# Delta-net inverse of a hybrid decoder layer: transposes moved from TensorE to VectorE

## The edit

Level 0 no longer comes from a TensorE turn. VectorE masks `k.k` (in PSUM, symmetric) to the neighbours of the diagonal, multiplies it per head by a new column of the table of scalars (minus beta times the exponential of a token's own log decay) and adds the identity: that is `T` at level 0. `U` is its transpose in blocks of 32x32, by VectorE, SBUF to SBUF. At levels 1 to 4 `T` is the block transpose of `U` by VectorE right behind the subtraction, in place of TensorE's four turns and the copy out of PSUM. TensorE loses the turns of level 0 (step 6) and those ahead of the products of levels 2 to 5; GpSimd loses level 0's masking and `T = I - A0`.

In the prologue, the first loads of the input projection wait for their own slots only, the low part of the modulated input is made by GpSimd, ScalarE makes one piece's high part ahead of the last group of tiles, and VectorE clears two tiles later than before.

```diff
             def pair_free(at, piece):
                 free = at.pieces_before(piece) - 6
                 if isinstance(free, int) and free <= 0:
-                    sp.wait_ge(sg["ada_used"], ADA_PARTS)
+                    sp.wait_ge(sg["ada_used"], ADA_PARTS - RAW // 2 + at.slot(piece, RAW) // 2 + 1)
...
 TensorE, delta_second
-                if s == 6:
-                    pe.wait_ge(sg["g_lev"], 6 * n + 1)
-                    for p in range(4):
-                        turn(R[2][:, p * P:(p + 1) * P], glev[:, 0, p, :], ident[:, :])
-                    for e in range(2):
-                        last = turn(R[4][0:NS, e * NS:(e + 1) * NS], glevs[:, 0, e, :], ident[0:NS, 0:NS])
-                    last.then_inc(sg["g_l1"], 1)
                 if s in PU:
                     l = PU.index(s) + 1
-                    pe.wait_ge(sg["g_lev"], 6 * n + l + 1)
+                    pe.wait_ge(sg["g_lev"], 5 * n + l)
                     if l == 1:
                         pe.wait_ge(sg["g_u1"], EARLIER + n + 1)
                     else:
                         pe.wait_ge(sg["g_unew"], 5 * n + l - 1)
-                    if l > 1:
-                        pe.wait_ge(sg["g_qkm"], EARLIER + n + 1)
-                        for p in range(4):
-                            turn(R[6][:, p * P:(p + 1) * P], gUi[:, p, :], ident[:, :])
...
 ScalarE, prologue
             for k in range(AHEAD):
                 split_hi(pos(S_BG), k - AHEAD)
+            split_hi(pos(S_BG), 0)
             a_out(ADA_BLOCKS // 2 - 1)
-            slab_hi(pos(S_BG), 0)
+            for k in range(1, 4):
+                split_hi(pos(S_BG), k)
...
 VectorE, prologue
-            nc.vector.memset(tab[:, :, :], 0.0)
-            for rows_ in (slice(NS, 2 * NS), slice(2 * NS, P)):
-                nc.vector.memset(xs[rows_, :], 0.0)
             dve.wait_ge(sg["c_exp"], 1)
...
                 ce[:, 2, 16:16 + P].rearrange("p (b k) -> p k b", k=KT), MUL).then_inc(sg["cs_made"], 1)
+            nc.vector.memset(tab[:, :, :], 0.0)
+            for rows_ in (slice(NS, 2 * NS), slice(2 * NS, P)):
+                nc.vector.memset(xs[rows_, :], 0.0)
...
-                    dve.wait_ge(sg["a_hi"], max(j - 1, 0))
+                    dve.wait_ge(sg["a_lo"], max(j - 1, 0))
                     steps[0] += 1
                     modulate(atmp[:, j % 2, :], R[2 + j % 4][:, 0:T], mods(KT + j), mods(j), ("pro_dve", steps[0]), "a_tmp")
-                    dve.wait_ge(sg["a_hi"], j + 1)
-                    tt_(alo[:, j, :], atmp[:, j % 2, :], ahi[:, j, :].bitcast(F32), SUB).then_inc(sg["a_lo"], 1)
...
 VectorE, the new column of the table
+                    stt(tab[0:m, :, 31 + a], bgT[0:m, a, 0:GH], -1.0, bge[0:m, a, :], MUL, MUL)
...
 VectorE, delta_prev (flip = nc.vector.transpose)
                 if s == 4:
...
                     last.then_inc(sg["g_a"], 1)
+                    dve.wait_ge(sg["g_w"], n)
+                    dve.wait_ge(sg["g_uts"], EARLIER + n)
+                    tt_(gUi[:, 0:2, :], R[6][:, :].rearrange("p (a k s) -> p a k s", a=2, k=2)[:, :, 0, :],
+                        levm[:, 0, :].unsqueeze(1).to_broadcast([P, 2, P]), MUL)
+                    tt_(gUs[0:NS, 0, :], R[5][0:NS, 128:160], levm[0:NS, 0, 0:NS], MUL).then_inc(sg["g_y"], 1)
...
                 if s == 5:
+                    dve.wait_ge(sg["g_y"], EARLIER + n + 1)
+                    dve.wait_ge(sg["g_ut"], 5 * n)
+                    for a in range(2):
+                        for e in range(2):
+                            stt(gT[:, 2 * a + e, :], gUi[:, a, :], gsc[:, e, 31 + a:32 + a], ident[:, :], MUL, ADD)
+                    for e in range(2):
+                        last = stt(gTs[:, e, :], gUs[0:NS, 0, :], gsc[0:NS, e, 33:34], ident[0:NS, 0:NS], MUL, ADD)
+                    last.then_inc(sg["g_t1"], 1)
+                    dve.wait_ge(sg["g_t1"], n + 1)
+                    flip(gUi[:, :, :].rearrange("p q s -> p (q s)"), gT[:, :, :].rearrange("p q s -> p (q s)"))
+                    flip(gUs[0:NS, :, :].rearrange("p e s -> p (e s)"), gTs[:, :, :].rearrange("p e s -> p (e s)")).then_inc(sg["g_u1"], 1)
                     silu_z(2 * n + 2, 1)
-                if s == 7:
-                    dve.wait_ge(sg["g_l1"], EARLIER + n + 1)
-                    tt_(gUi[:, :, :], ident[:, :].unsqueeze(1).to_broadcast([P, 4, P]), R[2][:, :].rearrange("p (q s) -> p q s", s=P), SUB)
...
-                if s in PU[1:]:
-                    l = PU.index(s) + 1
-                    dve.wait_ge(sg["g_pu"], 5 * n + l)
-                    dve.wait_ge(sg["g_tnew"], 4 * n + l - 2)
-                    copy(gT[:, :, :], R[6][:, :].rearrange("p (q s) -> p q s", s=P)).then_inc(sg["g_tnew"], 1)
                 if s in UT:
...
                     tt_(gUi[:, :, :], gUi[:, :, :], R[2][:, :].rearrange("p (q s) -> p q s", s=P), SUB).then_inc(sg["g_unew"], 1)
+                    if l < 5:
+                        dve.wait_ge(sg["g_unew"], 5 * n + l)
+                        flip(gT[:, :, :].rearrange("p q s -> p (q s)"), gUi[:, :, :].rearrange("p q s -> p (q s)")).then_inc(sg["g_tnew"], 1)
...
 GpSimd
+            for j in range(KT):
+                pool.wait_ge(sg["a_hi"], j + 1)
+                pool.wait_ge(sg["a_tmp"], j + 1)
+                pt(alo[:, j, :], atmp[:, j % 2, :], ahi[:, j, :].bitcast(F32), SUB).then_inc(sg["a_lo"], 1)
...
             def prev(n, between=None, cache=False):
-                level(n, 0)
                 level(n, 1)
-                pool.wait_ge(sg["g_lev"], 6 * n + 1)
-                pool.wait_ge(sg["g_tnew"], 4 * n)
-                pt(gT[:, :, :], ident[:, :].unsqueeze(1).to_broadcast([P, 4, P]), glev[:, 0], SUB)
-                pt(gTs[:, :, :], ident[0:NS, 0:NS].unsqueeze(1).to_broadcast([NS, 2, NS]), glevs[:, 0], SUB).then_inc(sg["g_t1"], 1)
                 level(n, 2)
```

More of the change, by code:

```diff
@@ L55 @@
 COUNTS_ON = {
-    "g_d": "h_turned", "g_kk": "h_ds", "g_l1": "h_ss", "g_uts": "h_o", "g_ss": "h_qexp", "g_ssln": "h_ln",
+    "g_d": "h_turned", "g_kk": "h_ds", "g_y": "h_ss", "g_uts": "h_o", "g_ss": "h_qexp", "g_ssln": "h_ln",
     "g_rs": "h_gexp", "g_qkt": "h_tok", "g_qpt": "h_sq", "g_ex": "h_ssln", "g_wcp": "h_rs", "g_ocp": "h_e",
@@ L224, in hybrid_layer @@
         pb = sb("pb", [P, 2, T])
-        tab = sb("tab", [P, GH, 31])
+        tab = sb("tab", [P, GH, 34])
         with ExitStack() as front:
@@ L239, in hybrid_layer @@
             bgs = sb("bgs", [P, 576])
+            bge = sb("bge", [P, 3, GH])
             with ExitStack() as part:
@@ L297, in hybrid_layer @@
             glev = sb("g_lev", [P, 2, 4, P])
-            glevs = sb("g_levs", [NS, 2, 2, NS])
             gQKm = sb("g_QKm", [P, 2, P])
@@ L308, in hybrid_layer @@
             gPUs = sb("g_PUs", [NS, 2, NS])
+            glevs = gPUs
             gQW = sb("g_QW", [P, 2, NB, 2, TS])
@@ L320, in hybrid_layer @@
             gn2 = sb("g_n2", [P, 2, T])
-            gsc = sb("g_sc", [P, 2, 31])
+            gsc = sb("g_sc", [P, 2, 34])
             gcw = sb("g_cw", [P, 4, 4])
@@ L772, in delta_second @@
                         for e in range(2):
-                            last = mm(R[5][0:NS, e * NS:(e + 1) * NS], glevs[:, 1, e, :], gUs[0:NS, e, :], start=True, stop=True)
+                            last = mm(R[5][0:NS, e * NS:(e + 1) * NS], glevs[:, e, :], gUs[0:NS, e, :], start=True, stop=True)
                     last.then_inc(sg["g_pu"], 1)
@@ L1032, in bg_steps @@
                     f(bgs[0:NS, 128:192], R[5][0:NS, 128:192], ACT.Exp)
+                    act.wait_ge(sg["bg_taken"], 1)
+                    f(bge[:, 0:2, :], bgT[:, 0:2, GH:2 * GH], ACT.Exp)
+                    f(bge[0:NS, 2, :], bgT[0:NS, 2, GH:2 * GH], ACT.Exp)
                     f(bgs[:, 192:576], R[3][:, 0:384], ACT.Exp).then_inc(sg["chunk_exp"], 1)
@@ L1376, in _ @@
             ts, tt_, stt, rec = nc.vector.tensor_scalar, nc.vector.tensor_tensor, nc.vector.scalar_tensor_tensor, nc.vector.reciprocal
-            copy = nc.vector.tensor_copy
+            copy, flip = nc.vector.tensor_copy, nc.vector.transpose
             MUL, ADD, SUB = ALU.mult, ALU.add, ALU.subtract
@@ L1502, in _ @@
             slab_lo(pos(S_BG), 0)
+            dve.wait_ge(sg["a_lo"], KT)
             for rows_ in (slice(NS, 2 * NS), slice(2 * NS, P)):
@@ L1767, in delta_prev @@
                     dve.wait_ge(sg["g_kk"], EARLIER + n + 1)
-                    dve.wait_ge(sg["g_lev"], 6 * n)
+                    dve.wait_ge(sg["g_lev"], 5 * n)
                     dve.wait_ge(sg["g_attn"], n)
@@ L1779, in delta_prev @@
                 if s == 5:
-                    silu_z(2 * n + 2, 1)
-                if s == 7:
-                    dve.wait_ge(sg["g_l1"], EARLIER + n + 1)
-                    tt_(gUi[:, :, :], ident[:, :].unsqueeze(1).to_broadcast([P, 4, P]), R[2][:, :].rearrange("p (q s) -> p q s", s=P), SUB)
-                    tt_(gUs[0:NS, :, :], ident[0:NS, 0:NS].unsqueeze(1).to_broadcast([NS, 2, NS]),
```

(24 more changed lines are left out.)

## The program it belongs to

```python
gam = jnp.cumsum(g_, axis=-1)
L = jnp.exp(jnp.where(incl, gam[..., :, None] - gam[..., None, :], -jnp.inf))
kb = k_ * b_[..., None]
A = jnp.where(strict, jnp.einsum('bhtd,bhsd->bhts', kb, k_) * L, 0.0)
rhs = jnp.concatenate([v_ * b_[..., None], kb * jnp.exp(gam)[..., None]], axis=-1)
X = lax.linalg.triangular_solve(A + eye, rhs, left_side=True, lower=True, unit_diagonal=True)
```

```python
mod = jnp.matmul(cs, w_ada[l]) + b_ada[l]
a = rmsnorm(h, norm_g[l, 0]) * (1.0 + sc1) + sh1
```

## Where the time went without the edit

| what | value |
| --- | --- |
| time, median of 3 runs (lowest to highest) | 3835.84 us (3831.84 to 3843.88) |
| time of the profiled execution | 3828.32 us |
| its span | 3826.8 us |
| PE busy | 3615.3 us (94%), 25051 matmuls |
| PEld busy | 3301.5 us (86%) |
| DVE busy | 2218.9 us (58%), 4395 instructions |
| ACT busy | 1805.4 us (47%) |
| POOL busy | 875.6 us (23%) |
| mean granted TensorE clock | 0.957 |
| chain that ended last | PE 81%, DVE 7%, issue 5%, ACT 3%, DMA 2%, POOL 1% |

### One profiled run, no edit

The page is one execution under the profiler, slowest core; times in us unless marked ns, Lnnn a source line. Parts: engine busy times, 40 slices in busy tenths (PEclk is TensorE's granted clock), DMA queues, the critical chain, the costliest instruction groups (busy, mean ns, idle before and its releaser), DMA issues.

```text
span 3826.8 us, 78578 instructions
## 1 busy us (share of the span) xinstructions
PE 3615.3 (94%) x25051; PEld 3301.5 (86%) x25051; DVE 2218.9 (58%) x4395; ACT 1805.4 (47%) x3850; POOL 875.6 (23%) x1035
## 2 busy tenths in 40 slices
PE   8899999999899999989999999999895999999997
PEld 2599999998889888888889898897684999999996
DVE  2466666646665666556555656546667545455555
ACT  1345445455544445546445444454463434444443
POOL 1022222201155444440344554411100000000000
PEclk9999999999999999999999999999996999999998
DMA  8645445469633334338543333368882555555553
GB/s 283 191 140 146 141 138 147 138 186 284 194 99 104 96 105 124 96 101 265 160 118 96 105 96 97 101 168 254 249 248 78 162 159 163 159 161 158 163 159 112
DMA packets 887591, 587.95 MB, mean 154 GB/s; under 512 B 23602, under 2 KB 820244, under 8 KB 886932
## 3 DMA queue, kind: packets, MB, share of 16 engines
q1 hardware_dynamic: 861268, 510.50, 46.6%
q0 software_dynamic: 26240, 76.41, 6.5%
HBM read 545.83 MB, written 40.99 MB: 153 GB/s over the span
## 4 chain that ended last, share of the span: by engine, by line
PE 81%; DVE 7%; issue 5%; ACT 3%; DMA 2%; POOL 1%; DVEq 0%; SPq 0%; ACTq 0%; POOLq 0%
PE acc L574 20%; PE acc L576 19%; PE acc L575 19%; PE acc L547 3%; PE bank L784 2%; PE bank L770 2%; PE bank L804 2%; PE bank L819 1%; ACT whi L991 1%; PE bank L586 1%; DVE wlo L1465 1%; PE bank L587 1%; DVE h_S L1619 1%; PE bank L768 1%; PE bank L657 1%
## 5 line engine op out<-in xcount | busy, mean ns | idle before, releaser
L1465 DVE TENSOR_TENSOR wlo<-raw,whi 128x512 fp32r<-128x512 f32 x1799 | 1285.9, 732 | 982.3 <-ACT whi L991 963.5
L991 ACT ACTIVATE whi<-raw 128x512 fp32r<-128x512 f32 x1799 | 1098.7, 628 | 955.2 <-PE acc L576 897.4
L574 PE MATMUL acc<-ahi,whi 128*128 128x288 f32 x4112 | 1311.3, 319 | 41.8 <-DVE alo L1957 16.2
L575 PE MATMUL acc<-alo,whi 128*128 128x288 f32 x4112 | 1239.2, 301 | 0.0
L576 PE MATMUL acc<-ahi,wlo 128*128 128x288 f32 x4112 | 1234.5, 300 | 0.0
L574 PEld LDWEIGHTS acc<-ahi,whi 128*128 128x128 f32 x4112 | 797.5, 194 | 66.0 <-issue 45.5
L575 PEld LDWEIGHTS acc<-alo,whi 128*128 128x128 f32 x4112 | 799.0, 194 | 13.2 <-issue 11.5
L576 PEld LDWEIGHTS acc<-ahi,wlo 128*128 128x128 f32 x4112 | 799.0, 194 | 0.0
L574 PE MATMUL acc<-ohi,whi 128*128 128x288 f32 x1792 | 539.2, 301 | 22.2 <-DVE olo L1993 9.6
L575 PE MATMUL acc<-olo,whi 128*128 128x288 f32 x1792 | 533.7, 298 | 0.0
L576 PE MATMUL acc<-ohi,wlo 128*128 128x288 f32 x1792 | 532.3, 297 | 0.0
(11 more groups left out here) (431 smaller groups left out, 4556.7 us busy)
## 6 DMA issues: line engine op xcount, KB each, us to landing
raw<-in_w_in SPq DMA_DIRECT2D x386, 512.0 KB, 4.1
raw<-in_w_ada SPq DMA_DIRECT2D x192, 512.0 KB, 4.7
raw<-in_w_up SPq DMA_DIRECT2D x128, 512.0 KB, 4.1
raw<-in_w_down SPq DMA_DIRECT2D x128, 512.0 KB, 3.8
raw<-in_w_out_gdn SPq DMA_DIRECT2D x64, 512.0 KB, 5.0
raw<-in_w_o SPq DMA_DIRECT2D x34, 512.0 KB, 5.0
raw<-in_w_out_hg SPq DMA_DIRECT2D x32, 512.0 KB, 5.3
g_S<-in_state_gdn POOLq DMA_DIRECT2D x32, 512.0 KB, 5.9
```

What stands on the lines that cost most here:

```text
L574: mm(bank[:, 0:T], whi[:, s, r, :], hi[:, kt, :], start=(kt == 0), stop=False, skip_group_check=True)
L575: mm(bank[:, 0:T], whi[:, s, r, :], lo[:, kt, :], start=False, stop=False, skip_group_check=True)
L991: f(whi[:, s], raw[:, r], ACT.Copy).then_inc(sg["hi_made"], 1)
L1465: tt_(wlo[:, s], raw[:, r], whi[:, s].bitcast(F32), SUB).then_inc(sg["lo_made"], 1)
```

## Expected

The prediction took TensorE, busy 94% of the span, to bound the kernel in the delta passes. Its terms, 39 + 31 - 32 + 7 = 45 us of 3836, gave 3790 us, range 3756 to 3820.

## Timing with the edit

Change in run time: -0.38%.

The changed kernel takes 3824.67 us (median of 11 runs, 3810.48 to 3831.42), against 3835.84 us before. The ratio is 0.9962, with a 95% interval of 0.9947 to 0.9977. Of 3835.84 us that is 14.6 us less (9 to 20), a third of the 45 us of the prediction; the two medians lie 11.2 us apart. The time is above the 3820 us where the predicted range ends. The profiled execution has a span of 3821.3 us, 5.5 us less than before.

A forecast was written before the change was run, and what follows sets the result against it.

The forecast's parts named there:

- 39 us of TensorE turns: Delta passes: removing 64 sets of turns (28 us) and 16 at level 0 (11 us) saves 39 us.
- 31 us of an old wait: TensorE's wait for GpSimd's mask ahead of step 6 goes, 31 us over 15 passes.
- 32 us of a new wait: TensorE's new wait at step 8 for VectorE's level 0, about 2 us in each of 16 passes.
- 7 us from the prologue: Prologue: two gaps in front of TensorE's products, 4.1 and 3.1 us, mostly close, saving 7 us.
- What bounds the kernel: Delta passes: TensorE, busy 94% of the span, runs in order; removed work comes off unless a new wait replaces it.
- that term (64 sets of turns at 0.44 us): Delta passes: 64 sets of four turns at 0.44 us each, 28 us, come off TensorE's path.
- The 11 us for the turns of level 0: Level 0: 16 sets at about 0.7 us with their small turns, 11 us, come off TensorE's path.
- The price of the transposes: VectorE's block transposes cost like the copy they replace, 0.69 us, with two steps of slack or more at levels 1 to 4.
- the length of VectorE's chain at level 0: Level 0 ahead of step 8: masks, weight piece, six operations and two transposes take some 6 us from 1052.9.
- The 2 us themselves: Step 8: TensorE's expected new wait of 1 to 3 us, about 2 us in each pass.
- the strongest way to the other side: GpSimd's masks hold up VectorE's level 0; TensorE waits 5 us at step 8, kernel about 3840 us; slower 0.05.

## Looking back

### Why the prediction was wrong

The prediction summed 39 us of TensorE turns and 31 us of an old wait as gains, 32 us of a new wait as loss and 7 us from the prologue: 45 us. The change gave 14.6 us (9 to 20).

**The main cause.** Level 0 moved to VectorE as operations with both tensor inputs in SBUF, placed where GpSimd works on tiles in SBUF, and VectorE had to wait for GpSimd. TensorE's new wait for level 0 was 65.8 us in 16 passes, not 32; these 34 us are more than the 30 us that are missing. In each pass one of VectorE's four scale-and-add operations took about 3 us (2989 to 3041 ns), while GpSimd ran a mask and two products back to back; the other three took 337 to 645 ns. With GpSimd's mask of level 2 and its work behind it held until level 0 was done, and nothing else changed, the four fell from 1029 to 362 ns in the mean, the wait to 22.7 us, and the kernel took 3764.51 us: 60 us less than the change as made, and 72 us (64 to 81) less than the kernel before. The Trainium skill, SBUF — State Buffer, section "SBUF: two separate sides", has the rule: a VectorE operation with two SBUF inputs and a GpSimd operation that reads SBUF use one pair of ports under an exclusive lock, and the loser "fully blocks". This trace agrees that the loser waits. It also shows a wait beyond a single GpSimd operation: 3.01 us in one pass, where the longest of those that it waited for took 1.27 us.

**What bounds the kernel: right.** TensorE is busy 94% before and after, and what left its stream did come off. With the turns of levels 1 to 4 alone replaced by block transposes the kernel took 3807.92 us, 28 us less (20 to 36), as the prediction had put that term (64 sets of turns at 0.44 us). The 11 us for the turns of level 0 were not measured by themselves.

**The price of the transposes: right.** Guessed at the copy's 0.69 us, measured 0.71, and with them alone TensorE had only 0.4 us of wait behind levels 1 to 4.

**The step that failed: the length of VectorE's chain at level 0.** The prediction put the six scale-and-add operations at 1.5 us a pass, from six that read one input from PSUM (four in 1.1 us). The shape was the same, but the place of the inputs and GpSimd's work beside them were not: four of them took 3.9 us a pass in the mean (62.2 us in 16 passes). Priced so, the chain is 2.8 us longer, and the wait 4 to 5 us instead of 2. With one input in PSUM there was no such wait: VectorE's mask of q.k took 267 to 270 ns in all 32 of its operations, each of which ran inside a GpSimd mask. The 2 us themselves were no sum: the prediction's own times for the first pass, 1058.9 against 1058.2 us, give 0.7 us. With the masks out of the way the wait was 1.4 us a pass.

The mechanism was in the prediction, as the strongest way to the other side, with a wait of 5 us a pass at level 0, 1 us more at later levels, and a chance of 5% for slower. Measured were 4.1 us a pass, 0.9 us in all at later levels, and a kernel that was still faster. Its price was off too: 6 us a pass would make 96 us of waits in place of 32, and by the prediction's other terms some 3855 us, not 3840. The collision belonged in the likeliest case, as the trace before already had it. Two VectorE operations with both inputs in SBUF, a subtraction of weights and a product, took 1.48 and 3.34 us beside GpSimd's masks, and 0.67 and 0.44 us at their fastest elsewhere:

```profile
1054.41 1.28 POOL L2237 TENSOR_TENSOR g_lev<-g_A,levm 128x512 f32<-128x512 f32 x1 [2.77 <-DVE g_As L1774]
1054.76 1.48 DVE L1465 TENSOR_TENSOR wlo<-raw,whi 128x512 fp32r<-128x512 f32 x1
1056.16 3.34 DVE L1763 TENSOR_TENSOR g_z<-g_ca,g_ce 128x288 f32<-128x288 f32 x1
```

**A shorter chain did not help.** With level 0 put a weight piece earlier in VectorE's order, the wait fell only by 9.5 us, to 56.3 us, since the operations still ended behind GpSimd's; the median time rose by 10 us, with the granted clock at 0.93 instead of 0.95 in these passes. Why the clock was lower there stays open.

**The clock was left out.** In the changed kernel the granted clock of the delta passes was 0.95, against 0.96 with the masks held, and TensorE was busy 10.1 us longer for the same matmuls. That is a sixth of the 60 us. That a longer wait lowers the clock is not shown: with level 0 put earlier the wait was shorter and the clock lower.

**The prologue, 7 us: wrong in one half, open in the other.** Two gaps of TensorE were to close. The one of 4.10 us closed to 0.23 us. The one of 3.13 us became 3.39 us, since TensorE there now waits for the low part of the modulated input, which GpSimd makes. In the profiled execution nothing was gained up to the delta passes (the first one reached its k.k products at 1053.0 us, before 1052.5): TensorE waited 5.48 us for adaLN weights near the start, and then multiplied at the lower clock (granted 0.83 from 20 to 40 us) for some us. In two other traces with this prologue the same point came at 1046.0 and 1047.2 us, 6.5 and 5.3 us earlier than before. What the prologue is worth by itself is not shown, as no run changed it alone.

### What to carry to other kernels

When work moves to VectorE, price it by rows whose inputs lie in the same places, PSUM or SBUF, and look at what GpSimd does in that stretch: here the same operation, with both inputs in SBUF, took 1029 ns in the mean beside GpSimd's work and 362 ns with that work moved behind it. Look at the longest one and not only at the mean: one in four took 3 us. When such a chain sets a wait of the bounding engine, look first for work of GpSimd that can start after it; one added wait on GpSimd made the delta passes 50.6 us shorter, against 14.6 us for the whole change. A shorter wait need not mean a shorter time: read the busy time and granted clock of the bounding engine in the same stretch.

### What the runs showed of the hardware

VectorE's block transpose in fp32, with its one input in SBUF, was not stretched at all: 711 to 714 ns in all 80 of them (128x512) in the changed kernel. With GpSimd's mask of level 2 and its work behind it held, one ran wholly inside a GpSimd operation without getting longer:

```profile
1229.08 2.00 POOL L2270 TENSOR_TENSOR g_vX<-g_vns,cm 32x1024 f32<-32x1024 f32 x1 [0.93 <-ACT g_vns L1236]
1230.25 0.71 DVE L1801 STREAM_TRANSPOSE g_T<-g_Ui 128x512 f32<-128x512 f32 x1
```

The collision cuts both ways: in one pass of the changed kernel VectorE's weight piece (two inputs in SBUF) took 1.15 us beside the masks, another one in the same pass 0.69 us, and GpSimd's small mask (32x64) at the end of that piece took 0.77 us. With level 0 put ahead of the weight piece the same mask took 0.36 to 0.38 us in all 16 passes.
